# A gated linear unit pipelined over four products, and a gated merge taken two products at a time

### What does this kernel compute?

```python
def s5_mixer(u, ...):
    ...
    y = jax.nn.gelu(y.reshape(bsz, s, SSM_WIDTH)).astype(u.dtype)
    return y * jax.nn.sigmoid(y @ w_glu + b_glu)

def reference(x, ...):
    h = rms_norm(x, norm_mix[l])
    z = h @ w_in[l]
    ...
    branch_a = window_attention(q, k, v, attn_sinks[l], bias) @ w_attn_branch[l]
    branch_b = s5_mixer(u, ...) @ w_ssm_branch[l]
    g_a, g_b = jnp.split(jax.nn.sigmoid(g), N_BRANCHES, axis=-1)
    x = x + (g_a * branch_a + g_b * branch_b) @ w_out[l]
    h = rms_norm(x, norm_ffn[l])
    x = x + conv_ffn(h, w_up[l], conv_w[l], conv_b[l], w_down[l])
    return rms_norm(x, norm_final)
```

### Which lines change?

On ScalarE, the copy to `ybr_hi` of product m is put behind the sigmoid of a later product: glu_s0 stands alone, then glu_s1 and ybr_hi 0, glu_s2 and ybr_hi 1, glu_s3 and ybr_hi 2 and 3. The unit's `high(ahead)` goes behind the product's own steps, for the glu products alone. On VectorE, `glu_y` of product m+1 comes before `ybr_lo` of product m, and the two unit splits stand after ybr_lo 0 and after ybr_lo 3. Two waits on `ybr_ready` are added: glu_y 2 and 3 wait until the buffer that they write has been read.

In branch b, the products 0 to 5 are taken two at a time: one multiply over two PSUM banks (520 columns) once both products are there, one addition over 520 columns, then `merged_lo` of the two products of the pair before, then the unit. The second bank is freed by a semaphore instruction of VectorE's queue of its own. The products 6 and 7 stay single, but `merged_lo` 4 and 5 both come with product 6.

```diff
-                high(ahead - (kind == "pre" and n < LOOK))
+                if kind != "glu":
+                    high(ahead - (kind == "pre" and n < LOOK))
...
                     copy(glu_s[n % 2][:, :, :].rearrange("p t n -> p (t n)"), ps[:, b, 0:M], ACT.Sigmoid, bias=bglu[:, n:n + 1]).then_inc(free, 1)
-                    act.wait_ge(glu_mul, n + 1)
-                    copy(ybr_hi[:, n, :], glu_y[n % 2][:, :]).then_inc(glu_half, 1)
+                    for m in ((), (0,), (1,), (2, 3))[n]:
+                        act.wait_ge(glu_mul, m + 1)
+                        copy(ybr_hi[:, m, :], glu_y[m % 2][:, :]).then_inc(glu_half, 1)
+                    high(ahead)
...
+            def glu_low(m):
+                dve.wait_ge(glu_half, m + 1)
+                tt(ybr_lo[:, m, :], glu_y[m % 2][:, :], f(ybr_hi[:, m, :]), ALU.subtract).then_inc(ybr_ready, 1)
+
             for m in range(KS):
                 wait_out(dve, "glu", m)
+                if m >= 2:
+                    dve.wait_ge(ybr_ready, m - 1)
                 tt(natural(glu_y[m % 2][:, :]), yT[:, m, :, :], glu_s[m % 2][:, :, :], ALU.mult).then_inc(glu_mul, 1)
-                dve.wait_ge(glu_half, m + 1)
-                tt(ybr_lo[:, m, :], glu_y[m % 2][:, :], f(ybr_hi[:, m, :]), ALU.subtract).then_inc(ybr_ready, 1)
-                lows(unit_of("glu", m) + LOOK)
+                if m:
+                    glu_low(m - 1)
+                if m == 1:
+                    lows(unit_of("glu", 0) + LOOK)
+            glu_low(KS - 1)
+            lows(unit_of("glu", KS - 1) + LOOK)
...
-            for m in range(KD):
+            for m in range(0, KD - 2, 2):
+                b, free = bank("b", m)
+                bank("b", m + 1)
+                dve.wait_ge(gates_ready, KD + m + 2)
+                two, other = slice(m, m + 2), slice(KD + m, KD + m + 2)
+                tt(sig[:, other, :], sig[:, other, :], ps[:, b:b + 2, 0:M], ALU.mult).then_inc(free, 1)
+                wait_out(dve, "b", m)
+                dve.sem_inc(bank_free[b + 1], 1)
+                wait_out(dve, "a", m + 1)
+                tt(sig[:, two, :], sig[:, two, :], sig[:, other, :], ALU.add).then_inc(mg_sum, 2)
+                if m:
+                    merged_low(m - 2)
+                    merged_low(m - 1)
+                lows(unit_of("b", m) + LOOK)
+            for m in range(KD - 2, KD):
...
-                if m:
-                    merged_low(m - 1)
+                if m == KD - 2:
+                    merged_low(m - 2)
+                merged_low(m - 1)
                 lows(unit_of("b", m) + LOOK)
             merged_low(KD - 1)
```

More of the change, by code:

```diff
@@ L116 @@
 PLAN = product_plan()
+assert [(_k, _n) for _k, _n, _ in PLAN].index(("b", 0)) % 4 == 0
 UNITS = PRE + W_END - W_K
```

### Where does the old version spend its time?

How to read it: one execution, slowest core, us unless ns; L and a number is a source line. 1 busy time by engine, 2 the same in 40 slices (tenths; PEclk the granted TensorE clock), 3 DMA queues, 4 the chain that set the end, 5 groups by cost and what they waited for, 6 DMA issues and landing times.

```text
span 517.6 us, 9009 instructions; the slowest of 8 cores (510.4 to 517.6 us)
## 1 busy us (share of the span) xinstructions
PE 473.7 (92%) x3553; PEld 449.4 (87%) x3553; DVE 388.8 (75%) x667; ACT 297.7 (58%) x508; POOL 71.6 (14%) x77
## 2 busy tenths in 40 slices
PE   7999989946999967999998999989999999999992
PEld 6888968835999966989988899989999999999991
DVE  2678985896799699873368789998888888755435
ACT  4775836622432992678955566686666665534330
POOL 2000036662895000000000000000000000010002
PEclk8899989986999997999997999989999999999997
DMA  8999472310342331453283455536555555455612
GB/s 227 330 329 333 152 221 58 107 41 0 102 144 82 126 127 46 158 153 102 64 260 148 163 188 175 170 124 198 167 200 172 196 171 197 167 199 168 185 58 81
DMA packets 31297, 81.37 MB, mean 157 GB/s; under 512 B 9048, under 2 KB 12920, under 8 KB 31128
## 3 DMA queue, kind: packets, MB, share of 16 engines
q1 hardware_dynamic: 28240, 79.30, 47.5%
q10 hardware_dynamic: 3016, 1.51, 1.2%
HBM read 77.90 MB, written 1.44 MB: 153 GB/s over the span
## 4 chain that ended last, share of the span: by engine, by line
PE 76%; DMA 10%; DVE 7%; issue 3%; ACT 3%; SPq 0%; DVEq 0%
PE ps L601 22%; PE ps L603 22%; PE ps L602 22%; DMA unit_raw<-in_xpt 4%; DMA x_ext<-in_xe 3%; PE ps L658 2%; DMA wu_raw<-in_wu 2%; PE ps L675 1%; PE ps L710 1%; DVE state_in_blocks L1377 1%; PE ps L667 1%; DMA unit_raw<-in_wu 1%; ACT unit_hi L827 1%; PE ps L711 1%; DMA stage<-in_xn 1%
## 5 line engine op out<-in xcount | busy, mean ns | idle before, releaser
L1226 DVE TENSOR_TENSOR unit_lo<-unit_raw,unit_hi 128x1024 fp32r<-128x1024 f32 (+1 forms) x108 | 130.9, 1216 | 36.8 <-ACT unit_hi L827 36.0
L827 ACT ACTIVATE unit_hi<-unit_raw 128x1024 fp32r<-128x1024 f32 (+1 forms) x121 | 126.5, 1046 | 30.0 <-DMA unit_raw<-in_wu 19.3
L601 PE MATMUL ps<-h2n_hi,unit_hi 128*128 128x258 f32 x304 | 86.9, 286 | 2.4 <-issue 2.4
L603 PE MATMUL ps<-h2n_hi,unit_lo 128*128 128x258 f32 x304 | 86.6, 285 | 0.0
L602 PE MATMUL ps<-h2n_lo,unit_hi 128*128 128x258 f32 x304 | 86.2, 284 | 0.0
L601 PE MATMUL ps<-h_hi,unit_hi 128*128 128x260 f32 (+2 forms) x224 | 66.5, 297 | 8.2 <-issue 8.2
L603 PE MATMUL ps<-h_hi,unit_lo 128*128 128x260 f32 (+2 forms) x224 | 64.8, 289 | 0.0
L602 PE MATMUL ps<-h_lo,unit_hi 128*128 128x260 f32 (+2 forms) x224 | 64.6, 288 | 0.0
L601 PEld LDWEIGHTS ps<-h2n_hi,unit_hi 128*128 128x128 f32 x304 | 58.0, 191 | 2.6 <-issue 2.6
L602 PEld LDWEIGHTS ps<-h2n_lo,unit_hi 128*128 128x128 f32 x304 | 57.9, 191 | 0.0
L603 PEld LDWEIGHTS ps<-h2n_hi,unit_lo 128*128 128x128 f32 x304 | 57.7, 190 | 0.0
(11 more groups left out here) (313 smaller groups left out, 1075.7 us busy)
## 6 DMA issues: line engine op xcount, KB each, us to landing
unit_raw<-in_wu SPq DMA_DIRECT2D x106, 512.0 KB, 3.4
stage<-in_xn SPq DMA_DIRECT2D x17, 512.0 KB, 14.5
unit_raw<-in_xpt SPq DMA_DIRECT2D x14, 512.0 KB, 11.9
wu_raw<-in_wu SPq DMA_DIRECT2D x4, 512.0 KB, 9.1
x_ext<-in_xe SPq DMA_DIRECT2D x1, 1536.0 KB, 13.9
x<-in_xe SPq DMA_DIRECT2D x1, 1040.0 KB, 8.8
out<-x ACTq DMA_DIRECT2D x5, 128.0 KB, 1.9
u_steps<-u_feature SPq DMA_DIRECT2D x16, 32.5 KB, 2.5
```

The costliest lines, as they stand in the source:

```text
L601: mm(out, lh, rh, start=first, stop=False)
L603: return mm(out, ll, rh, start=False, stop=last)
L827: return nc.scalar.activation(out, in_, func, **kw)
L1226: tt(slot_lo[b][:, c, :], slot_raw[b][:, c, :], f(slot_hi[b][:, c, :]), ALU.subtract).then_inc(unit_ready[b], 1)
```

### How fast was the old version?

| | us |
|---|---|
| median of 3 runs | 518.77 |
| lowest and highest run | 518.25, 520.93 |
| the profiled execution, its own time | 519.45 |
| its span, slowest core (core 7) | 517.6 |
| spans of the cores 0 to 7 | 510.4, 514.4, 515.4, 510.4, 513.5, 515.4, 514.3, 517.6 |

### Faster or slower?

The kernel needs nearly the same time, 0.38% less.

| | before | after |
|---|---|---|
| median, us (12 runs each) | 520.13 | 517.38 |
| profiled execution, its own time | 519.45 | 518.53 |
| its span, slowest core | 517.6 (core 7) | 516.7 (core 4) |

The ratio of after to before is 0.9962, 95% interval 0.9948 to 0.9975: 0.38%, or 2.0 us, faster. Two of the twelve executions of the kernel before (531.93 and 562.44 us) fell in a slower state and are left out of the ratio, which is therefore not that of the medians above. The forecast, 1.9 us of 518.77, is a ratio of 0.9963. The change is smaller than the 0.5% that the prediction took as the least that can be told, though the interval leaves out 1, and 517.38 lies between 514.4 and 519.0. The path to the number was less exact than the number, as the rows show.

The account below looks back on a forecast made before the run. VectorE was taken to bound the kernel from the gated linear unit to out0. 3.6 us won up to out0 less 1.7 for half clock gives 1.9 us: forecast 516.9 us, range 514.4 to 519.0.

Parts of the forecast that it names:

- VectorE is the bound, and the half clock behind b0 counts little: VectorE sets the pace from gated linear unit to out0; of 2.3 us lost to half clock, only 0.81 counts.
- Part 1: Gated linear unit, new order: all of b0's stall goes, with 0.4 us to spare.
- rival C: Gated linear unit: ScalarE and VectorE still wait for each other; 518.3, gain between 0 and 1 us; chance 0.10.
- Part 2: Branch b: a pair costs 3.29 us, 0.16 less than 3.45; three pairs save 0.5 us.
- Part 3: Behind pair 0, VectorE waits 1.08 us for b6's unit; out0's eighth tile still comes 3.58 us earlier.
- Part 4: In out0: full clock through branch b, then waits of 1.8 and 1.7 us and half clock, charged 1.7 us.
- Rival A: Out0's gaps do not halve the clock, or b6's unit lands by 272.5: 514.0 to 515.8 us; chance 0.29.
- Rival B: b6's unit lands later, the gain gone at 9.5 us after issue: 521.4 us or more; chance 0.06.

Follow-up runs that it names:

- kernel with four pieces: The changed kernel with the 1040 KB residual load cut into four of 260 KB, each issued behind a unit of its own; ratio to before 0.9941.
- idle matmuls: The changed kernel with 18 matmuls that compute nothing needed put into out0's waits; ratio to before 0.9928.
- Both: The changed kernel with the residual load in four pieces and 18 idle matmuls in out0; ratio to before 0.9911, median 513.56 us.
- last kernel with splits on GpSimd: The changed kernel with the residual load in four pieces and the lo splits of b4's, out0's and out1's units on GpSimd; ratio to before 0.9971.

### Why was the prediction right, and where it was not?

The number was right: 1.9 us forecast, 2.0 measured (0.9948 to 0.9975, which is 1.3 to 2.7 us). It was so in part by luck. The prediction is 3.6 us won up to out0 and 1.7 lost to the clock behind it; the means over the cores are 3.2 and 1.3. Two terms were each too large by 0.4, and the two errors cancel. Step by step:

- *VectorE is the bound, and the half clock behind b0 counts little.* Right, and the cores of the kernel before show it. From b0's fourth tile to out0's seventh, cores 0, 1, 3 and 4 take 15.5 us, with 15 matmuls at half clock or fewer behind b0 and none on core 4. Cores 2, 5, 6 and 7, with 22 to 25 of them, take 16.4 to 16.7. Core 7 (16.39) loses 0.84 by it, and not 2.3, where 0.81 was read as VectorE's wait.
- *Part 1, the gated linear unit.* Right, and rival C did not come about: b0 0.12 us behind a7, and no wait for `ybr_lo` but 0.2 us for the fourth tile on core 3 (there VectorE had stood idle for 0.65 us before its second glu_y). The last `ybr_lo` ended at 268.55 + 0.43 = 268.98 and b0 wants it at 268.47 + 9 x 0.1207 = 269.56: 0.6 us to spare, for 0.4 predicted. On core 1 of the kernel with four pieces this margin was not enough, when a unit came late to the new place of ScalarE's copy; the prediction did not look for that.
- *Part 2, the pairs.* Mis-sized. The addition starts 0.90 us after the multiply, not 0.82: 0.21 idle behind the semaphore instruction where that row has 0.13. A pair costs 3.34 for 3.29, and three save 0.3, not 0.5. They have a second effect, of about the same size, that was not in that term: they make VectorE ask later for the late unit. I had that in the arithmetic of part 3 and did not see that it adds to the worth of the pairs. The estimate worked out from the formula of the Trainium skill ("VectorE: DVE Perf Modes", section on the TRN2 errata), 0.157 us a merged instruction or 0.9 us for the three pairs, is further from what was measured than my 0.5.
- *Part 3, the unit behind the residual.* The mechanism was right and the chain as foreseen, DMA, ScalarE's copy, VectorE's split. The size failed: one figure of 1.08 us for a thing that is 2.08, 1.75 and 1.03 on three cores and nothing on five. The forecast has out0's seventh tile 286.42 - 268.62 = 17.8 us after a7; four cores without the wait have 16.7, which is the forecast less 1.08, and the three with it 18.3 to 18.9. I took core 7's landing of 7.6 us for a property of the kernel; it is 8.6 on the core that was slowest this time.
- *Part 4, the clock.* Right in kind and place: full clock through branch b, half behind out0's waits, on seven of eight cores. The size is a little off. The idle matmuls show 1.5 us behind the seventh tile for the 1.7 charged, and over the cores it runs from nothing (core 3) through 1.3 to 1.5 (four cores) to 1.9 to 2.4 (the three). Core 4 of the kernel before, from which the 1.7 was taken, lost only 1.4 there by the same measure (22.5 us, the other seven cores 21.1): at full clock the matrix engine waits 0.2 us for the eighth tile, and half clock hides that. The waits of out0 that I read as 1.8 and 1.7 us are 1.63 and 1.26 on core 4, with 0.18 for the bank and 0.28 at the third tile: 3.4 in all, of the 3 to 4 announced.
- *The slowest core.* The forecast was made for core 7 of one execution. For its stretch it says 42.45 - 1.9 = 40.55. No core of the changed kernel has that: five have 38.5 to 39.3, three 41.7 to 41.8, and the mean is 40.05. The slowest core is one of the three, so on the profiled execution only 0.9 us is gained, and 2.0 over the twelve runs, near the 1.9 by which the mean of the cores fell. That the forecast falls on the measured number comes in part from a mixture of two kinds of cores that I had not thought of. In the profile of before this was there to be seen: the landing differed by core, 7.6 and 5.5 us, and I used the second only for a rival.
- *Rival A* named two kindnesses, and three kernels make them by hand. Clock alone: 515.2 of 518.77 is 0.9931, measured 0.9928. Unit alone: 515.8 is 0.9943, measured 0.9941. Both: 514.0 is 0.9908, measured 0.9911. The stretch agrees less well: 3.7 us won for 3.6 with the clock, 2.4 for 3.0 with the unit, 4.1 for 4.7 with both. By it the unit's price of 1.1 us is too high for the mean of the cores, five of which never paid it.
- *Rival B*, the landing beyond 9.5 us, did not come about: 8.6 was the longest seen.

The three cores with the wait lose 2.7 us against the other five, for waits of 1.03 to 2.08. The two parts of the stretch tell why: 1.7 us ahead of the seventh tile, about the length of the wait, and 1.1 behind it, where 22 to 24 matmuls ran at half clock on the three and 12 or 13 on four of the five. Two points stay open: why the landing is near 8 us on some cores and near 6 on others, and what decides whether the clock halves behind a given wait, and for how long.

### What carries over to other kernels?

When an engine other than the matrix engine sets the pace, merging its instructions pays only if both inputs are there in time; remove the stall ahead of it first, and test the parts apart, since here one of them alone loses. The large load in the weights' queue delayed the unit behind it in both places where it was put; cut into pieces it delayed none. Where the matrix engine must wait briefly and often, a handful of idle matmuls in the wait can keep its clock, here for 1.5 us of the time. And where cores differ, follow the same stretch on all of them: the slowest core of one execution carries terms that the others do not have.

### What did the runs show of the hardware?

**GpSimd and VectorE excluded each other where both read two inputs in SBUF.** A split on GpSimd stretched VectorE's addition from 0.70 to 2.56 us, its end 0.55 us behind GpSimd's. VectorE's multiplies with one input in PSUM, at 269.35 and 270.72 in the same rows, ran beside GpSimd at their usual 0.42 (0.75 for two) and 0.69 us. The Trainium skill, "SBUF — State Buffer", section "SBUF: two separate sides", says that the two share a pair of ports as an exclusive lock that is held for a whole instruction, and that a VectorE instruction with two inputs in SBUF takes part in it against a GpSimd instruction that reads SBUF; the rows agree on both counts.

**The clock halved behind short waits.** On core 4 the matrix engine waited 0.18, 0.28 and 1.63 us in out0, with matmuls at full clock between, and 0.34 us behind the last of these waits the clock halved. On seven of eight cores it halved in out0, and no single wait there was over 1.65 us. Core 3, with waits of 1.33 and 1.63 us, kept its full clock, and so did four cores of the last kernel with splits on GpSimd, with waits of 1.86, 0.50 and 1.62. So the waits alone do not say on which core it falls; idle matmuls in them kept it on all eight.

**A semaphore instruction between dependent instructions of VectorE costs 0.1 to 0.2 us.** The addition follows 0.21 us after the multiply's end with it, and 0.03 without; in rows 7 the distance with it is 0.13.
